# Modulation tiles in slots of their own, fewer of them in the mixing stage

**Profile.** How to read it: one execution, slowest core, us unless ns; L and a number is a source line. 1 busy time by engine, 2 the same in 40 slices (tenths; PEclk the granted TensorE clock), 3 DMA queues, 4 the chain that set the end, 5 groups by cost and what they waited for, 6 DMA issues and landing times.

```text
span 604.1 us, 8963 instructions; the slowest of 8 cores (594.4 to 604.1 us)
## 1 busy us (share of the span) xinstructions
PE 528.1 (87%) x3359; PEld 396.7 (66%) x3359; DVE 398.4 (66%) x745; ACT 287.4 (48%) x672; POOL 96.9 (16%) x113
## 2 busy tenths in 40 slices
PE   4899969769998989999999999998899957877675
PEld 3776646546665779899999999897767745222221
DVE  3887985476698855788868878766932187433334
ACT  3747422146425544699989645454444123111112
POOL 1000000021012111033424001011300023332210
PEclk9999998889997999999999999999899978555555
DMA  8889434583861139599879989964476629999994
GB/s 234 252 241 308 144 105 139 173 292 102 309 190 41 36 102 315 177 280 283 301 222 314 324 287 303 337 222 153 141 234 221 199 97 309 336 339 340 339 351 171
DMA packets 33626, 139.85 MB, mean 231 GB/s; under 512 B 3877, under 2 KB 4144, under 8 KB 29296
## 3 DMA queue, kind: packets, MB, share of 16 engines
q1 hardware_dynamic: 27648, 100.68, 51.5%
q0 software_dynamic: 5648, 38.26, 18.9%
q10 hardware_dynamic: 288, 0.36, 0.3%
HBM read 139.15 MB, written 0.13 MB: 231 GB/s over the span
## 4 chain that ended last, share of the span: by engine, by line
PE 60%; DMA 19%; DVE 15%; ACT 3%; issue 3%; SPq 0%; DVEq 0%; ACTq 0%
PE psum L546 17%; DMA experts<-in_experts,expert_i 13%; PE psum L545 8%; DMA ring<-in_tiles 6%; PE psum L502 6%; PE psum L504 5%; PE psum L503 5%; DVE w_lo L1531 3%; DVE acc L1709 2%; PE psum L653 2%; PE psum L647 2%; PE psum L627 1%; PE psum L1117 1%; PE psum L1012 1%; PE psum L1003 1%
## 5 line engine op out<-in xcount | busy, mean ns | idle before, releaser
L1531 DVE TENSOR_TENSOR w_lo<-ring,w_hi 128x512 fp32r<-128x512 f32 x106 | 74.6, 744 | 31.5 <-ACT w_hi L1148 30.6
L502 PE MATMUL psum<-h,w_hi 128*128 128x256 f32 (+1 forms) x256 | 77.8, 304 | 8.9 <-DVE w_lo L1531 7.0
L546 PE MATMUL psum<-ff,w_hi 128*128 128x448 f32 x256 | 80.8, 374 | 0.0
L1148 ACT CAST w_hi<-ring 128x512 fp32r<-128x512 f32 x106 | 61.0, 618 | 39.6 <-DMA ring<-in_tiles 31.9
L546 PE MATMUL psum<-h,w_hi 128*128 128x448 f32 x256 | 79.8, 375 | 0.0
L503 PE MATMUL psum<-h,w_hi 128*128 128x256 f32 (+1 forms) x256 | 73.1, 286 | 0.0
L504 PE MATMUL psum<-h,w_lo 128*128 128x256 f32 (+1 forms) x256 | 73.0, 285 | 0.0
L2034 DVE CUSTOM_DVE_ANT_0 experts<-experts,psum 128x1024 f32<-128x1024 f32 x32 | 39.0, 1221 | 51.0 <-DMA experts<-in_experts,expert_i 48.2
L545 PE MATMUL psum<-ff,w_lo 128*128 128x224 f32 x248 | 66.5, 268 | 0.3 <-DVE w_lo L1531 0.3
L502 PEld LDWEIGHTS psum<-h,w_hi 128*128 128x128 f32 x256 | 50.4, 197 | 18.5 <-issue 13.4
L1531 DVE TENSOR_TENSOR w_lo<-ahead,w_hi 128x512 fp32r<-128x512 f32 x70 | 47.1, 710 | 21.0 <-ACT w_hi L1148 19.6
(11 more groups left out here) (371 smaller groups left out, 978.8 us busy)
## 6 DMA issues: line engine op xcount, KB each, us to landing
ring<-in_tiles SPq DMA_DIRECT2D x80, 512.0 KB, 6.4
ahead<-in_tiles SPq DMA_DIRECT2D x65, 512.0 KB, 6.8
more_ring<-in_tiles SPq DMA_DIRECT2D x43, 512.0 KB, 7.1
const<-in_const POOLq DMA_DIRECT2D x1, 1504.0 KB, 10.3
mixT<-in_x SPq DMA_DIRECT2D x2, 512.0 KB, 9.2
const<-in_const POOLq DMA_DIRECT2D x2, 512.0 KB, 8.0
xT<-in_x_kept SPq DMA_DIRECT2D x1, 896.0 KB, 7.9
ks<-in_filt_w POOLq DMA_DIRECT2D x1, 512.0 KB, 6.4
```

Of the source, the lines that this page charges most:

```text
L502: mm(out, weight[0], moving[0], start=start, stop=False, skip_group_check=skip)
L546: step = mm(banks[bank][:, 0:2 * KEPT], w[0], both, start=begin, stop=last and c == DC - 1)
L1148: nc.scalar.copy(w_hi[:, turn(j) % 2, half(n)], tile_of(j)[:, half(n)]).then_inc(tile_rounded, 1)
L1531: tt(w_lo[:, turn(j) % 2, half(n)], tile_of(j)[:, half(n)], w_hi[:, turn(j) % 2, half(n)], ALU.subtract).then_inc(rest_by_vector, 1)
```

**Timings so far.**

- time, median of 3 runs: 605.77 us (605.32 to 607.61)
- the profiled execution's own time: 605.43 us
- its span, slowest core (the eight cores): 604.1 us (594.4 to 604.1)
- busy: TensorE, VectorE, ScalarE, GpSimd: 528.1, 398.4, 287.4, 96.9 us
- mixing stage's tiles: to about 200 us
- output projection and norm: about 210 to 245 us
- MLP, its products: 245.3 to 411.9 us
- moved in all: 139.85 MB, mean 231 GB/s
- highest rate in a fortieth of the span: 351 GB/s

**Task.**

```python
# first block
proj = rms_norm(x, norm_mix_pre) @ w_in             # 1024 x 3600
cv = short_conv3(proj[..., :N_CONV], conv_w, conv_b)
...                                                 # mLSTM heads and two FFT convolutions
x = x + rms_norm(mix @ w_out, norm_mix_post)        # 1024 x 1024
ff = square(relu(rms_norm(x, norm_mlp_pre) @ w_mlp_in)) @ w_mlp_out   # 1024 x 4096, 4096 x 1024
x = x + rms_norm(ff, norm_mlp_post)
# second block
mod = silu(c) @ w_ada + b_ada                       # 1024 x 6144, one vector of six parts
sh1, sc1, g1, sh2, sc2, g2 = split(mod, 6)
h = rmsnorm(x, norm1_g) * (1 + sc1) + sh1           # attention and pooling follow
x = x + g1 * mixed
h2 = rmsnorm(x, norm2_g) * (1 + sc2) + sh2
x = x + g2 * peer_ffn(h2)                           # 128 experts of each token, fetched by index
```

**Patch.**

- 16 instead of 24 modulation tiles stand ahead of the MLP (13 in the mixing stage, 3 beside the output projection; all 24 were in the mixing stage), and 32 instead of 24 beside the MLP's tiles (14 and 18; 12 and 12).
- Until the output projection, a modulation tile is no longer put into the ring. The first eight may lie in the more slots, as before, the others in the ahead slots as these open.
- The more slots open after mixing tile 8, not 6.
- The sums of the six parts stand at other places; the last one stands in the pooling stage, and the rows that need it are made later. Two sums, not three, stand ahead of the columns' transposition.
- GpSimd asks for the transform tables (1504 KB) when the first filter taps have been windowed, not when the tables before them have landed.

```diff
-ADA_AFTER = [("mix", s) for s in (9, 12, 12, 13, 14, 15, 15, 15, 16, 17, 18, 18, 18, 18, 19, 19, 21, 21, 21, 21, 22, 23, 23, 23)]
-ADA_AFTER += [("mlp_in", n) for n in (3, 5, 8, 10, 13, 15, 18, 20, 25, 27, 29, 31)]
-ADA_AFTER += [("mlp_out", n) for n in (1, 2, 4, 5, 10, 11, 13, 14, 16, 17, 19, 20)]
-SUM_AFTER = [("mix", 15), ("mix", 20), ("out", 2), ("mlp_in", 22), ("mlp_out", 7), ("mlp_out", 22)]
+ADA_AFTER = [("mix", s) for s in (12, 13, 14, 14, 15, 15, 16, 16, 19, 21, 21, 23, 23)] + [("out", n) for n in (1, 2, 3)]
+ADA_AFTER += [("mlp_in", n) for n in (2, 4, 6, 8, 10, 12, 14, 16, 20, 22, 24, 27, 29, 31)]
+ADA_AFTER += [("mlp_out", n) for n in (1, 2, 6, 7, 9, 10, 12, 13, 15, 16, 20, 21, 23, 24, 26, 27, 29, 30)]
+SUM_AFTER = [("mix", 16), ("out", 5), ("mlp_in", 18), ("mlp_out", 4), ("mlp_out", 18), ("pool_in", 0)]
-MIX_VECTORS = 3
+COLUMN_VECTORS = 2
...
     if slot in MORE_OF:
         return opened or name == "ada" and n < DC
+    if name == "ada" and not opened:
+        return slot in AHEAD_OF
     return slot in RING_OF or name != "peer_q" or n < 8
...
-    opening = {PLACE["mix", 6]: [(slot, None) for slot in MORE_OF],
+    opening = {PLACE["mix", 8]: [(slot, None) for slot in MORE_OF],
                PLACE["mix", 18]: [(slot, "kernels_mixed") for slot in AHEAD_OF[0:2]],
                PLACE["mix", 21]: [(slot, "spec_summed") for slot in AHEAD_OF[2:6]],
                STREAM["out"] + 1: [(slot, "out_h_rest") for slot in (*AHEAD_OF[6:], *MORE_OF)]}
...
         def ada_bank(v):
-            return banks[(2, 6, 7, 7, 6, 7)[v]][:, 0:QUARTER]
+            return banks[(2, 7, 6, 7, 6, 7)[v]][:, 0:QUARTER]
...
             if s == 22:
                 nc.tensor.wait_ge(spec_multiplied, TT)
-                nc.tensor.wait_ge(mod_copied, 2)
...
         for n in range(2, DC):
-            if n == 5:
+            if n == 7:
                 mod_columns()
-            if n == 7:
-                nc.tensor.wait_ge(mod_copied, MIX_VECTORS)
...
         whole_tokens(base, 0, 2, P)
+        sum_ada(N_MOD - 1)
...
-            rest_tile(base + n + 1)
-            if n == 5:
+            rest_tile(split_at("out", n + 1))
+            for a in ada_after("out", n):
+                add_ada(a)
+            if n == 7:
                 read_mods()
...
-        nc.gpsimd.wait_ge(taps_loaded, 32)
+        nc.gpsimd.memset(v_sb[:, :, :, P:P + 1], 1.0).then_inc(ones_ready, 1)
+        nc.gpsimd.wait_ge(taps_windowed, 1)
         nc.gpsimd.dma_start(c1[:, windows:N_CONST1], const1_d[:, windows:N_CONST1]).then_inc(taps_loaded, 16)
-        nc.gpsimd.memset(v_sb[:, :, :, P:P + 1], 1.0).then_inc(ones_ready, 1)
```

More of the change, by code:

```diff
@@ L451, in summed_at @@
     def summed_at(v):
-        return v + 1 + (v >= MIX_VECTORS)
+        return v + 1 + (v >= COLUMN_VECTORS)
     ada_normed, ada_h_rounded, ada_h_rest = sem("ada_normed"), sem("ada_h_rounded"), sem("ada_h_rest")
@@ L682, in sum_ada @@
                 nc.tensor.wait_ge(conv_scaled, 3)
-            if v == 1:
-                nc.tensor.wait_ge(spec_products, 2)
-            if v >= MIX_VECTORS:
+            if v >= COLUMN_VECTORS:
                 nc.tensor.wait_ge(mod_copied, v)
@@ L828, in tensor_program @@
         turn_mixed(hm, (0, 1, 2, 5))
-        base = STREAM["out"]
         def out_half(n, part):
-            j = base + n
+            j = PLACE["out", n]
             nc.tensor.wait_ge(*rest_at(j, part))
@@ L846, in tensor_program @@
         for n in range(2, DC):
-            if n == 5:
+            if n == 7:
                 mod_columns()
-            if n == 7:
-                nc.tensor.wait_ge(mod_copied, MIX_VECTORS)
-            product3(banks[n][:, KEPT_COLS], base + n, kept_parts)
+            product3(banks[n][:, KEPT_COLS], PLACE["out", n], kept_parts)
             for v in sum_after("out", n):
@@ L902, in tensor_program @@
             if i == 6:
-                nc.tensor.wait_ge(mod_copied, N_MOD)
+                nc.tensor.wait_ge(mod_copied, N_MOD - 1)
             for k in range(RING):
@@ L1029, in tensor_program @@
         base = STREAM["value2"]
+        nc.tensor.wait_ge(mod_copied, N_MOD)
         tokens_tile(base, 0, 6, KEPT_BLOCK)
@@ L1216, in copy_mods @@
                 nc.scalar.wait_ge(mod_summed, summed_at(v))
-                src = banks[(2, 6, 7, 7, 6, 7)[v]][:, 0:QUARTER]
+                src = banks[(2, 7, 6, 7, 6, 7)[v]][:, 0:QUARTER]
                 dst = (turns, gates)[v][:, :] if v < 2 else mod_rows[:, v - 2, :]
@@ L1326, in square_out @@
             act(square[:, n % RING, KEPT_COLS], banks[n][:, KEPT_COLS], ACT.Square).then_inc(out_squared, 1)
-        base = STREAM["out"]
         for n in range(DC):
             if n:
-                round_tile(base + n + 1)
+                round_tile(split_at("out", n + 1))
             if n == DC - 1:
-                round_half(base + DC + 1, 0)
-            square_out(n, (tile_used, used_at(base + n)), 0)
+                round_half(split_at("out", DC + 1), 0)
+            square_out(n, (tile_used, used_at(PLACE["out", n])), 0)
             copy_mods("out", n)
@@ L1337, in scalar_program @@
                 nc.scalar.copy(first[:, :], banks[0][:, KEPT_COLS]).then_inc(out_copied, 1)
-        round_half(base + DC + 1, 1)
+        round_half(split_at("out", DC + 1), 1)
         nc.scalar.wait_ge(norm_summed, 2)
@@ L1444, in scalar_program @@
         round_tile(base + 4)
+        copy_mods("pool_in", 0)
         nc.scalar.wait_ge(att_peak, 1)
@@ L1836, in read_mods @@
         def read_mods():
-            nc.vector.wait_ge(mod_summed, MIX_VECTORS + 1)
+            nc.vector.wait_ge(mod_summed, COLUMN_VECTORS + 1)
             for n in range(2):
@@ L1846, in read_mods @@
             nc.vector.wait_ge(vector_chain, chain())
-        base = STREAM["out"]
         for n in range(1, DC):
-            rest_tile(base + n + 1)
-            if n == 5:
+            rest_tile(split_at("out", n + 1))
+            for a in ada_after("out", n):
+                add_ada(a)
+            if n == 7:
                 read_mods()
-        rest_tile(base + DC + 1)
+        rest_tile(split_at("out", DC + 1))
         reciprocal_root(2)
@@ L1950, in vector_program @@
         add_mod_row(gain1_row, 0, row_consts[:, 0, :]).then_inc(gain_ready, 1)
-        add_mod_row(gain2_row, 3, row_consts[:, 1, :]).then_inc(gain_ready, 1)
         for i in range(PARITIES):
@@ L1973, in vector_program @@
         nc.vector.wait_ge(late_loaded, 32)
+        nc.vector.wait_ge(mod_copied, N_MOD)
+        add_mod_row(gain2_row, 3, row_consts[:, 1, :]).then_inc(gain_ready, 1)
         add_mod_row(scale_row, 2, mod_consts[:, 1, :]).then_inc(vector_chain, 1)
```

**Outcome.** The edit saved 1.5% of the run time.

The changed kernel takes 597.04 us (median of 4 runs, 596.23 to 597.55) beside 605.89 us for the kernel before (605.32 to 607.61); the ratio is 0.9849, 95% interval 0.9834 to 0.9864. The profiled execution's slowest core has a span of 595.9 us, and the eight spans have a mean of 590.1 us, where it was 599.4 us before. In all medians and ratios, executions in which the cores of a die (cores 0 to 3 or 4 to 7) show a lower granted clock than the others are left out; for two of the experiments that leaves one execution each, and their stages are read on the six cores whose clock is not lower.

A forecast was written before the change was run, and what follows sets the result against it. The mixing stage was taken to bound what the change can touch. Gains of 5 (gate), 4 (tiles), 3 (adds) and 1 us (clock), less 3.5 us given back: 605.8 - 13 + 3.5, about 596 us, range 589 to 603.

The forecast's parts named there:

- 5 us from the gate's wait: Mixing stage: TensorE's 5.1 us wait on the output gate leaves with the 5.08 us load ahead of it; 5 us gained.
- 1 from the granted clock: Mixing stage: 1 us gained from the granted clock, 0.91 in a stretch where TensorE was busy 14.86 of 20 us.
- Asking for the tables later clears the load of 11.42 us, of which TensorE felt about 3: Mixing stage: the 11.42 us load stands beside the tables' own transfer; a later request clears it, TensorE feeling about 3 us.
- the 4 us taken from the waits on tiles' low halves: Mixing stage: of TensorE's 5.8 us of waits on the low halves of tiles, 4 us are gained.
- 3 us from the wait on the modulation adds: Mixing stage: of TensorE's 5.0 us wait on the modulation adds, led back to the ring, 3 us are gained.
- The MLP was charged 1.5 us: MLP: 32 adds beside it instead of 24, DMA share from 0.91 close to full; 1.5 us lost.
- the argument from the rows: MLP: eight more adds, 10.4 us over both halves, fit between tiles, with VectorE busy 78.73 of 100 us.
- The strongest rival: MLP tiles late by 5% of 166 us, 8 us; mixing gives only 4 us; kernel 610 us; slower was given 0.07.
- The adds beside the output projection were charged 1 us: Output projection: the modulation adds placed beside it lose 1 us.
- Behind the MLP the forecast had 1 us: Pooling stage, behind the MLP: the last sum, which now stands there, loses 1 us.

**Why the prediction was right, and where a step of it was wrong.**

The total was right: forecast 596 us, range 589 to 603, measured 597.04 us. One step of it failed, and that the sum still came out is partly luck: a gain put down to the tables' later request came from the ring instead, the clock gave more than was counted, and the tables' part, counted as a gain, was a loss.

**Main cause, shown.** In the kernel before, modulation tiles stood in the ring of five slots until VectorE added them, so that mixing tile 19 was asked for only when tile 18 had been used, and tile 20 only when an add behind tile 19's low half was done. Two loads of 5.05 and 5.08 us, with rounding, low half and an add of 1.29 us between them, stood one after the other on the chain ahead of the output gate. With all 24 adds kept at full length but their tiles kept out of the ring (and 16 of them not loaded), the stretch from the first spectrum product to the first head scores fell from 43.7 to 32.7 us (31.9 with the change), and the kernel took 594.76 us. With the ring as it was and the adds cut to 64 of 1024 columns, that stretch stayed at 42.8 us. Not loading the 16 tiles also took traffic away; an estimate from loads with nothing beside them (3.2 to 3.6 us) puts that at some 3 of the 11 us.

**"5 us from the gate's wait", and 1 from the granted clock: right in kind, too small.** The stretch gave 11.8 us. TensorE's wait on the output gate was 5.1 us, behind the second of the two loads. Behind the first, TensorE waited another 3.2 us, for the low half of tile 19; together that is the 8.3 us that it was idle from 100 to 140 us (busy 16.84 and 14.86 of 20 us twice). The rest is the clock. In the kernel before, TensorE was busy 36.21 of the stretch's 44.5 us (slowest core) at a granted clock of 0.92; with the modulation tiles out of the ring (slowest core again) it did the same products in 32.70 us at 1.00. That is 3.5 us, where the prediction had 1. The clock fell after the idle time: TensorE did nothing from 112 to 114 us, and from 116 to 118 us it was busy at 0.50 (kernel before; length, TensorE, weight loads, VectorE, ScalarE, GpSimd, clock, DMA share, GB/s).

```profile
112.00:114.00 2.00, 0.00 (x0) 0.00 (x0) 0.70 (x2) 1.35 (x3) 0.00 (x0) 1.00 0.98 399
...
116.00:118.00 2.00, 2.00 (x11) 2.00 (x11) 1.90 (x2) 0.00 (x0) 0.00 (x0) 0.50 0.00 0
```

The Trainium skill, TensorE: Matmul & The Clock Gate, "What's actually happening", has the array's clock at 1.2 GHz when idle and at 2.4 GHz when busy, with the slow one as the default that activity lifts; the rows agree, 0.50 being 1.2 GHz just after idle time and 1.00 being all of a stretch at 2.4 GHz.

**"Asking for the tables later clears the load of 11.42 us, of which TensorE felt about 3", most of the 4 us taken from the waits on tiles' low halves: wrong, this is the step that failed.** Those waits did fall, from 5.8 to 2.0 us, but 3.2 us of that was the wait for tile 19, the ring's doing. At the load of 11.42 us TensorE waited 0.5 us. Nor did that load run beside the tables: they had landed at 40.3 us, and it began at 45.95 us. The tables moved alone changed nothing (605.03 us, ratio 0.9993, 0.9968 to 1.0018), and the load stayed at 11.34 us. It is long where SyncE asks for five tiles for the more slots just ahead of it. In the changed kernel those five are asked for after mixing tile 8 instead of 6, from 49.3 us, and the tables, behind the first windowed taps, at 56.2 us: the change put the two bursts on top of each other, and the ring tile's load took 17.32 us. With the tables' request put back and the rest of the change kept, that load left the chain, the first spectrum product came 2.4 us and the MLP 3.1 us sooner, and the one execution took 592.20 us. The Trainium skill, DMA: Bandwidth & Descriptors, "Queues, rings and completion order", says that each DMA engine serves the queues that have work in turn, packet by packet; the trace fits that, as with a transfer on GpSimd's queue beside it a load on SyncE's took 17.32 instead of 11.42 us.

**3 us from the wait on the modulation adds, which the prediction led back to the ring like the others: about right in size, wrong in origin.** TensorE's wait for the first sum fell from 5.0 to 2.6 us. It isn't the ring's: with the tiles out of the ring and all adds at full length it stayed at 5.0 us. It is VectorE's time; with the adds cut short and nothing else changed it fell to 1.0 us, and the first spectrum product came 6.9 us sooner. In the changed kernel the whole part up to that product became 1.1 us longer all the same, as the tables' collision took the gain back.

**Given back.** The MLP was charged 1.5 us and took 0.3 (166.6 to 166.9 us): the argument from the rows, that 8 more adds fit between tiles, held, with the DMA share at 0.96. The strongest rival, tiles late in the MLP, did not come about. The adds beside the output projection were charged 1 us; the part from the head scores to the MLP, which holds them, became 2.1 us shorter, and their own price was not measured. Behind the MLP the forecast had 1 us, and 3.1 us were lost: 1.0 up to the attention scores, 1.1 from the second output projection to its norm, 1.4 in the expert products, less 0.4 elsewhere. On the quicker cores (five before, four after) the way to the scores is 33.3 to 33.4 us before and 34.1 after, so the last sum, which now stands there, costs about 0.7 us. For the second item the granted clock differs between cores of the same execution. Busy time from 50 to 60 us behind the MLP's end, core 0 and then core 5 of the changed kernel:

```profile
447.70:457.70 10.00, 8.75 (x108) 5.83 (x106) 0.19 (x1) 1.33 (x3) 0.00 (x0) 1.00 0.22 58
```

```profile
451.60:461.60 10.00, 8.75 (x83) 5.69 (x85) 1.89 (x5) 2.08 (x7) 0.00 (x0) 0.85 0.00 0
```

Core 0, at 1.00, takes 6.2 us from the projection to the norm, core 5, at 0.85, 7.8 us, for the same work. Why the drop falls there on six of eight cores after the change, and what lengthened the experts' part, was not tried and stays open. With 16 tiles not loaded but all adds placed as before, the part behind the MLP took 193.7 us, so it isn't the moved sum alone.

**Which part brought what.** Allowing modulation tiles in the ring again, with all the rest of the change kept, cost 5 to 6 us (602.10 us, ratio 0.9943, against 597.04 us, ratio 0.9849); undoing only the tables' part gained. With 13 modulation tiles in the stage instead of 24, the stretch of the two loads is short even with the ring shared (32.0 us); by the plan and the traces, the rule earns its time earlier, by keeping the burst for the more slots one tile further from TensorE.

**What to carry to other kernels.**

For each tile of a stream, write down which tile's release lets it be asked for, and compare that lead with the length of a load: here an add of 1.3 us on another engine had a bare load of 5 us behind it, because its end was what freed the slot. Before a wait is put down to a load, ask the waits of that load's own window; the sum over 200 us put 3.2 us under the wrong load. Count idle time and the slower clock behind it together. And before moving a transfer off one busy moment, look up when it really lands, and what else the same change opens where it is moved to.

**What the runs showed of the hardware.**

The length of a tile's load followed what was asked for around it (kernel before, slowest core). Ring tiles of 512 KB with nothing else asked for close by, at 62.0, 66.0, 70.1 and 101.4 us, landed after 3.2 to 3.6 us. The one at 107.58 us, with two more tiles asked for within 0.9 us behind it, took 5.05 us, at 295 GB/s for the core meanwhile. The one at 45.95 us, right behind five others, took 11.42 us, at 325 GB/s. In the changed kernel, with the 1504 KB of tables asked for some 3 us behind it as well, it was 17.32 us at 294 GB/s. So one tile alone takes about a third of the time of the last of six, and a lead of one tile was not enough. The other thing not expected: the granted clock behind the MLP differed between cores that ran the same program, 1.00 against 0.85 over the ten microseconds at the same distance from the MLP's end.
